# Attention scores issued by head pairs, and gate rows made by transposes

### Which function is being tuned?

```python
def attention(q, k, v):                       # q, k: 128 nope + 64 rotary elements per head
    scale = dh ** -0.5
    def one_block(qi):                        # blocks of 128 queries
        s = jnp.einsum('bqhd,bkhd->bhqk', qi, k, preferred_element_type=jnp.float32) * scale
        p = jax.nn.softmax(s, axis=-1).astype(v.dtype)
        return jnp.einsum('bhqk,bkhd->bqhd', p, v)
...
# context queries read the 128 context keys; latent queries read 128 cached and 256 latent keys
qp = mla_queries(hp, w_dq[j], q_a_norm[j], w_uq[j], q_norm[j])
op = mla_output(attention(qp, kp, vp), w_o[j])
os_ = mla_output(attention(qs, jnp.concatenate([kc, axial_rope(ks_)], axis=1),
                           jnp.concatenate([vc, vs_], axis=1)), w_o[j])
...
# each sub-layer's output is scaled by a gate vector (one per token group) before the residual add
```

### What was edited?

Head tiles are reordered so that the two heads of a pair come one after the other for the same query tile. The scores of both are issued together: two nope products, then the two rotary products, which sit on the two row halves and write to two banks. Two pairs (four tiles) are issued ahead in place of three tiles. Turned probabilities get four places in place of two, and the products with the values are issued for two heads at a time, after a query tile of the next pair has been turned. VectorE copies the outputs of two heads in the same order. The gate rows are issued as transposes in place of products with the identity.

```diff
--- before.py
+++ after.py
@@ -204,7 +204,7 @@
         junk = xn_a[:, 1152:1152 + MH * QK]
         rt = xn_a[:, 1152:1152 + 1024].rearrange("p (b h a m) -> p b h a m", b=4, h=MH, a=2)
         PR = kq_a[:, 0:4 * TOK].rearrange("p (b n) -> p b n", b=4)
-        PT = xn_a[:, 768:768 + 2 * 896].rearrange("p (b n) -> p b n", b=2)
+        PT = [kq_a[:, 4 * TOK:4 * TOK + 896]] + [xn_a[:, 896 * n:896 * n + 896] for n in range(3)]
         OT = HT
 
         (act_a, sgm_a, yt_a) = lay([FT * TOK, 2 * NPIECE * 512, NPIECE * D])
@@ -454,8 +454,8 @@
             return mslot[(e * PER + MOE_CHUNKS.index(label)) % MRING].rearrange("p (k n) -> p k n", k=k)
 
         TILES = [("k", 3), ("k", 0), ("k", 1), ("k", 2), ("q", 0), ("q", 1), ("q", 2)]
-        HEAD_TILES = [(h, t) for h in range(MH) for t in range(NT)]
-        AHEAD = 3
+        HEAD_TILES = [(2 * hp + hh, t) for hp in range(MH // 2) for t in range(NT) for hh in range(2)]
+        PAIRS_AHEAD = 2
         TURNS = [(t, g) for t in range(NT) for g in range(GROUPS)]
         w_release, sq_at, added = {}, {}, {}
 
@@ -599,7 +599,7 @@
                         bank, full = fill(("gb", n, s, half))
                         for k in range(4):
                             m = which * KT + 4 * half + k
-                            last = mm(bank[:, k * P:(k + 1) * P], modT[:, layer, m, s:s + 1].to_broadcast([P, P]), ident, start=True, stop=True)
+                            last = tp(bank[:, k * P:(k + 1) * P], modT[:, layer, m, s:s + 1].to_broadcast([P, P]), ident)
                         last.then_inc(full, 1)
 
             def token_major(name, label, lhs, kt, width):
@@ -976,36 +976,41 @@
                 for q in range(3):
                     pe.wait_ge(*drained(("hT", i, q)))
 
-            def scores(n):
-                h, t = HEAD_TILES[n]
-                bank, full = fill(("s", n))
-                r = 64 * (h % 2)
+            def scores(pair):
+
+                h, t = HEAD_TILES[2 * pair]
                 k0, kn = (0, P) if t == 0 else (P, 3 * P)
-                mm(bank[:, 0:kn], qTn[:, h, t * P:(t + 1) * P], kTn[:, h, k0:k0 + kn], start=True, stop=False)
-                mm(bank[:, 0:kn], qTr[r:r + 64, h // 2, t * P:(t + 1) * P], kTr[r:r + 64, h // 2, k0:k0 + kn],
-                   start=False, stop=True).then_inc(full, 1)
+                banks = [fill(("s", 2 * pair + hh)) for hh in range(2)]
+                for hh in range(2):
+                    mm(banks[hh][0][:, 0:kn], qTn[:, h + hh, t * P:(t + 1) * P], kTn[:, h + hh, k0:k0 + kn], start=True, stop=False)
+                for hh in range(2):
+                    r = 64 * hh
+                    mm(banks[hh][0][:, 0:kn], qTr[r:r + 64, h // 2, t * P:(t + 1) * P], kTr[r:r + 64, h // 2, k0:k0 + kn],
+                       start=False, stop=True).then_inc(banks[hh][1], 1)
 
             def values(h):
 
                 for t in range(NT):
-                    pe.wait_ge(*drained(("pT", NT * h + t)))
+                    pe.wait_ge(*drained(("pT", HEAD_TILES.index((h, t)))))
                 bank, full = fill(("o", h))
-                mm(bank[:, 0:P], VV[:, 0, h * VH:(h + 1) * VH], PT[:, h % 2, 0:P], start=True, stop=True)
+                mm(bank[:, 0:P], VV[:, 0, h * VH:(h + 1) * VH], PT[h % 4][:, 0:P], start=True, stop=True)
                 for k in range(3):
-                    last = mm(bank[:, P:3 * P], VV[:, 1 + k, h * VH:(h + 1) * VH], PT[:, h % 2, P + 256 * k:P + 256 * k + 256],
+                    last = mm(bank[:, P:3 * P], VV[:, 1 + k, h * VH:(h + 1) * VH], PT[h % 4][:, P + 256 * k:P + 256 * k + 256],
                               start=(k == 0), stop=(k == 2))
                 last.then_inc(full, 1)
 
-            for n in range(AHEAD):
-                scores(n)
+            for pair in range(PAIRS_AHEAD):
+                scores(pair)
             mod_group_columns("mla")
             for n, (h, t) in enumerate(HEAD_TILES):
-                if n + AHEAD < len(HEAD_TILES):
-                    scores(n + AHEAD)
+                if n % 2 == 0 and n // 2 + PAIRS_AHEAD < len(HEAD_TILES) // 2:
+                    scores(n // 2 + PAIRS_AHEAD)
                 blocks(("pT", n), [PR[:, n % 4, k * P:(k + 1) * P] for k in range(1 if t == 0 else 3)], (pr_ready, n + 1), 3 if n == 3 else 0)
-                if t == 1 and h > 0:
-                    values(h - 1)
+                if t == 1 and h % 2 == 1 and h > 1:
+                    values(h - 3)
+                    values(h - 2)
             gate_rows(1, 2, 2)
+            values(MH - 2)
             values(MH - 1)
             for h in range(MH):
                 pe.wait_ge(*drained(("o", h)))
@@ -1691,9 +1696,9 @@
                 h, t = HEAD_TILES[n]
                 b = bank_of(("pT", n))
                 if t == 0:
-                    pair = (PT[:, h % 2, 0:P], b[:, 0:P])
+                    pair = (PT[h % 4][:, 0:P], b[:, 0:P])
                 else:
-                    pair = (PT[:, h % 2, P:896].rearrange("p (k q) -> p k q", k=3)[:, :, (t - 1) * P:t * P],
+                    pair = (PT[h % 4][:, P:896].rearrange("p (k q) -> p k q", k=3)[:, :, (t - 1) * P:t * P],
                             b[:, 0:TOK].rearrange("p (k q) -> p k q", k=3))
                 evacuate(("pT", n), [pair])
 
@@ -2191,8 +2196,10 @@
                 v.tensor_scalar(pr, pr, psum_[:, n:n + 1], None, ALU.mult).then_inc(pr_ready, 1)
                 if n == 4:
                     add_group_bias("mla", ((1, 4),), 4)
-                if t == 2 and h > 0:
-                    head_out(h - 1)
+                if t == 2 and h % 2 == 1 and h > 1:
+                    head_out(h - 3)
+                    head_out(h - 2)
+            head_out(MH - 2)
             head_out(MH - 1)
             for j, (n0, w_) in enumerate(WO_COLS):
                 gated_update("wo", j, n0, w_, j == len(WO_COLS) - 1, 2)
```

### What does the profiler show before the change?

How to read it: one execution, slowest core, us unless ns; L and a number is a source line. 1 busy time by engine, 2 the same in 40 slices (tenths; PEclk the granted TensorE clock), 3 DMA queues, 4 the chain that set the end, 5 groups by cost and what they waited for, 6 DMA issues and landing times.

```text
span 1927.1 us, 31902 instructions
## 1 busy us (share of the span) xinstructions
PE 1868.0 (97%) x13783; PEld 1307.0 (68%) x13783; DVE 546.3 (28%) x1189; ACT 400.0 (21%) x901; POOL 113.9 (6%) x112
## 2 busy tenths in 40 slices
PE   7999999999999999999999999999999999999998
PEld 4654656889899888554785453668644456888795
DVE  2640336135555102164443000211012111111133
ACT  2221227011001001353322110311112111212120
POOL 0000111000000000000002000120020102020200
PEclk9999999999999999997999999999999999999998
DMA  8723137246542334233085556998679999999894
GB/s 313 275 97 106 69 129 243 88 141 209 177 151 76 97 106 177 74 140 131 15 307 203 177 200 201 359 387 308 222 261 391 384 373 316 363 366 372 314 389 160
DMA packets 232975, 427.27 MB, mean 222 GB/s; under 512 B 16693, under 2 KB 87700, under 8 KB 232510
## 3 DMA queue, kind: packets, MB, share of 16 engines
q1 hardware_dynamic: 218496, 411.65, 60.3%
q0 software_dynamic: 10192, 11.74, 1.8%
q10 hardware_dynamic: 4142, 1.72, 0.3%
HBM read 425.77 MB, written 26.51 MB: 235 GB/s over the span
## 4 chain that ended last, share of the span: by engine, by line
PE 89%; DMA 3%; DVE 3%; SPq 2%; issue 1%; ACT 1%; ACTq 0%; POOL 0%; POOLq 0%; DVEq 0%
PE bank L1129 24%; PE bank L612 11%; PE bank L853 10%; PE bank L1296 6%; PE bank L1222 6%; PE bank L905 6%; PE bank L662 4%; PE bank L1160 2%; PE bank L727 2%; DMA ring<-in_moe_w_gate_dram 2%; PE bank L517 2%; SPq L2596 2%; PE bank L948 1%; PE bank L576 1%; PE bank L937 1%
## 5 line engine op out<-in xcount | busy, mean ns | idle before, releaser
L1129 PE MATMUL bank<-ring,HTXN 128*32 128x384 f32 (+3 forms) x3104 | 282.2, 396 | 6.4 <-issue 4.6
L1390 ACT ACTIVATE arena<-bank 128x512 f32<-128x512 f32 (+4 forms) x317 | 141.0, 508 | 577.6 <-PE bank L853 176.9
L1129 PEld LDWEIGHTS bank<-ring,HTXN 128*32 128x32 f32 (+2 forms) x3104 | 204.3, 121 | 77.6 <-issue 54.1
L1129 PE MATMUL bank<-arena,HTXN 128*32 128x384 f32 (+3 forms) x2336 | 221.2, 393 | 3.1 <-DVE HTXN L2293 2.2
L1129 PEld LDWEIGHTS bank<-arena,HTXN 128*32 128x32 f32 (+2 forms) x2336 | 156.8, 122 | 61.7 <-issue 42.6
L2356 DVE TENSOR_TENSOR arena<-arena,bank 128x512 f32<-128x512 f32 x120 | 76.8, 684 | 402.9 <-PE bank L1129 389.5
L612 PE MATMUL bank<-ring,HTXN 128*128 128x512 f32 (+4 forms) x528 | 153.0, 452 | 1.0 <-DVE HTXN L2180 1.0
L1735 ACT ACTIVATE arena<-bank 128x512 f32<-128x512 f32 x120 | 65.0, 597 | 365.5 <-PE bank L1129 330.2
L612 PEld LDWEIGHTS bank<-ring,HTXN 128*128 128x128 f32 x528 | 96.2, 190 | 57.1 <-issue 47.2
L853 PE MATMUL bank<-HTXN,arena 128*128 128x192 f32 x704 | 121.4, 326 | 0.0
L905 PE MATMUL bank<-ring,arena 128*128 128x256 f32 x528 | 115.9, 383 | 2.6 <-DVE arena L2107 2.6
(11 more groups left out here) (371 smaller groups left out, 1926.4 us busy)
## 6 DMA issues: line engine op xcount, KB each, us to landing
ring<-in_moe_w_up_dram SPq DMA_DIRECT2D x53, 1024.0 KB, 10.3
ring<-in_moe_w_gate_dram SPq DMA_DIRECT2D x49, 1024.0 KB, 8.4
ring<-in_w_mod_dram SPq DMA_DIRECT2D x24, 2048.0 KB, 9.2
ring<-in_moe_w_down_dram SPq DMA_DIRECT2D x48, 1024.0 KB, 7.7
arena<-in_moe_w_down_dram SPq DMA_DIRECT2D x40, 1024.0 KB, 9.8
arena<-in_moe_w_gate_dram SPq DMA_DIRECT2D x39, 1024.0 KB, 8.5
arena<-in_moe_w_up_dram SPq DMA_DIRECT2D x35, 1024.0 KB, 8.4
ring<-in_w_in_dram SPq DMA_DIRECT2D x10, 2048.0 KB, 10.6
```

Of the source, the lines that this page charges most:

```text
L1129: last = mm(bank[row:row + rows_, col:col + cn], xe[:, i, k, at:at + rows_], wt[:, c0:c0 + cn], start=(k == 0 and col == 0), stop=(k == KT ...
L1390: return act_fn(out, in_, ACT.Copy)
```

### What were the times without the change?

| what | value |
|---|---|
| time, median of 3 runs | 1921.36 us (1915.39 to 1921.83) |
| the profiled execution, its span | 1927.1 us |
| TensorE busy | 1868.0 us, 97% of the span |
| VectorE busy | 546.3 us, 28% |
| ScalarE busy | 400.0 us, 21% |
| chain that ended last, TensorE's share | 89% |
| nope score products (line 984), 48 instructions | 19.4 us |
| rotary score products (line 985), 48 instructions | 21.3 us |
| gate rows (line 602), 128 instructions | 15.1 us |

### What did the forecast say?

TensorE was taken to set the time in the steady attention part, busy 31.97 of 33.00 us. Rotary overlap 6.5, gate rows 5 and idle time about 1 us sum to 12.5 us: 1909 us, range 1902 to 1918.

### Did it help?

Faster: a run takes 0.58% less time than it did.

The changed kernel takes 1902.59 us, median of 8 runs (1898.48 to 1910.83), beside 1915.59 us for the kernel before, median of 8 runs on the same occasions (1908.36 to 1921.83). The ratio is 0.9942 with a 95% interval of 0.9923 to 0.9961: 11.1 us faster (1915.59 x 0.0058), between 7.5 and 14.8 us. The ratio goes by the means, which are 11.2 us apart; the medians are 13.0 apart.

What follows compares the result with a forecast made beforehand.

Steps and rivals of the forecast that it cites:

- The overlap: Attention scores: a head pair's two rotary products may run at once; 8.4 us if full, 6.5 us counted for partial overlap.
- Two pairs ahead removes about 1 us of idle time: Attention stage: issuing two pairs ahead, with deferred values, was to remove about 1 us of the stage's idle time.
- The gate rows: Gate-row groups of 16 blocks: transposes save 1.7 us each; three of four groups count, 5 us, the last gains nothing.
- The rival that it ends slower because the clock stays low: Steady attention part: clock stays at 0.56, its 33 us take some 59, kernel about 1935 us; chance of slower 0.04.

### Why was the prediction right in its total, and where its terms were wrong?

The prediction was 1909 us, 12.4 us below the 1921.36 us then known. The kernel takes 1902.59 us, at the lower end of the predicted 1902 to 1918, since the kernel before had a median of only 1915.59 us on the same occasions. The gain is 11.1 us (7.5 to 14.8) by the ratio of the means. It has the forecast size, but two of the three terms behind it were wrong, in opposite directions, and in part that is luck.

**The main cause.** The rotary products on the two row halves run at once. With each rotary product put back behind its own nope product, and the rest of the change kept, the kernel took 1919.16 us, a ratio of 1.0015 (0.9992 to 1.0038) to the kernel before, against 0.9942 with the change whole. In the trace, two heads then take 15.12 us in place of 12.46. Part of that loss in time is a lower clock in those runs (0.990 against 0.994 in the mean), and no run shows whether the edit caused it. At equal clock (span times mean granted clock, averaged over the runs) the kernel before takes 1901.3 us, the changed one 1891.0 and this one 1898.7, so 7.7 of the 10.3 us gained are lost without the side-by-side products. The second cause is the gate rows, 5.0 us by the same measure. The two make more than 10.3 us together, so the new order by itself costs some 2.4 us, if the two effects add up; no run had it alone.

**The overlap was counted too small.** The prediction reckoned 8.4 us for full overlap and took 6.5, since a float32 product is two instructions and might overlap only in part. The two products take 0.85 us together where each took 0.84, so the overlap is full. TensorE's busy time for two heads fell from 12.77 to 10.62 us, by 2.15, or 8.6 us for four such pairs (an estimate): the discount was the mistake. A smaller effect was not in the prediction. A nope product takes 0.84 us behind a rotary one, 0.73 behind a transpose as in the kernel before, and 0.69 when the two nope products of a pair stand together. So against the kernel before the grouping gives 0.04 us a product; the other 0.11 only undo what standing behind a rotary product would cost. The Trainium skill bears on both. Its page "TensorE: Matmul & The Clock Gate", part 3 on packing small matmuls, says that tiles on different row groups compute at once; the trace agrees (0.85 us for two). The Trainium skill's page "TensorEngine Tiling (Array Packing)", section "Key Properties", says that changing the tiling mode drains TensorE; the 0.15 us between 0.84 and 0.69 is in keeping with it, though no run separates it from other causes.

**"Two pairs ahead removes about 1 us of idle time" was the step that failed.** Idle time of TensorE for two heads rose from 0.41 to 1.84 us, and in the whole attention stage from 4.5 to 9.1 us (of 70.92 and 59.19 us, at granted clocks of 0.86 and 0.94). Eight PSUM banks go round in turn, and with four tiles ahead the transposes of a tile get the bank that held the scores of a tile two further on, and the next scores that of a tile four back. TensorE waits for that tile's exponential, and ScalarE has a copy in front of it that needs TensorE's last transposes: 0.93 and 0.91 us for two heads. With five banks for the scores alone, those waits vanished and two heads took 11.26 us in place of 12.46; 0.87 us came back as a wait for VectorE, and the kernel was 2.5 us faster than the changed one at equal clock. The waits stayed at 0.93 and 0.91 when the scores were made longer, so they are not a shortage of work ahead. No run tells the pair order, the four tiles ahead and the deferred values apart. Without the overlap, the new order would have cost 1.94 us for two heads of the steady part (15.12 against 13.18).

**The gate rows were sized right.** The prediction gave 1.7 us to each of three groups, 5 us, and nothing to the fourth, in front of waits for VectorE. Measured in the trace: 1.82 us for each of three, 5.5 us, and of the fourth the 0.9 us of a half went into a longer wait (1.50 in place of 0.60 us). With the gate rows multiplied again the kernel took 1909.90 us (ratio 0.9962, 0.9943 to 0.9981), 3.8 us of the gain by timing and 5.0 at equal clock, which agree with 5.5.

**The sum in place of the prediction's.** The stage from the first score product to the output projection took 70.92 us at a granted clock of 0.86 before and takes 59.19 at 0.94 now. Times the clock that is 61.0 and 55.6 us, 5.4 less, of which 1.8 is a group of gate rows. So the attention gives 3.6 us by the stage (2.9 by four times the 0.72 us that two heads gain in the steady part), where the prediction had 7.5, and the gate rows 5.5: 8.4 to 9.1 us, an estimate. The runs at equal clock give 10.3 and the timed runs 11.1 with an interval from 7.5. What lies between these is not told apart by the runs.

**The rival that it ends slower because the clock stays low** did not come true: the steady part ran at a granted clock of 1.00 after the change as well, and the whole stage at 0.94 where it had run at 0.86.

### What carries over to other kernels?

Look for two products of at most 64 rows that can lie on different row halves and write to different banks, and issue them next to each other: here, in float32 with 384 columns, the second was nearly free (0.85 us for two, 0.84 for one). Grouping by row count saved a little more. When more work is issued ahead, write down which bank each fill takes over and what its last reader still waits for, because a common rotation can tie TensorE to another engine's queue in a way that the count of tiles ahead doesn't show. A gain on the busiest engine counts only where the next instruction doesn't wait for another engine.

### What did the runs show that was not expected?

- The granted clock varies between executions of one kernel, in places that the change doesn't touch: 0.91 and 0.98 in the last 127 us of the two traces, with 116.0 us of TensorE work in both. In the kernel before, the granted clock was 0.56 in the 22 us from 880.3, so mostly at the lower of its two levels (1.2 and 2.4 GHz), after TensorE had waited 1.99 us and then 0.88 us. After the change TensorE waited 2.71 us and 0.99 us at the same place, and the 26 us from there ran at 0.93. What sets it off is not shown by these runs. The first line is of the kernel before, the others are of the changed one:

```profile
880.31 0.46 PE L984 MATMUL bank<-arena 128*128 128x128 f32 x2 [0.88 <-ACT arena L1658]
...
866.86 1.92 PE L576 MATMUL bank<-ring,arena 128*32 128x512 f32 x16 [2.71 <-DMA ring<-in_w_mod_dram]
...
871.24 0.68 PE L985 MATMUL bank<-arena 128*128 128x128 f32 x4 [0.99 <-ACT arena L1663]
```

- The executions of the changed kernel fall into two groups by it: 1898 to 1904 us at mean clocks of 0.995 to 0.997, and 1908 to 1911 us at 0.990 to 0.991. Between 1898 and 1911 us that spread is as large as the effect of the change, so single spans could not be compared here.
